# Seven-product tiles in the memory layers and in the last layer of a fused two-block model

### What is the reference?

```python
def memory_cross_attention(h, mem, wq, wkv, wo):     # h, mem: 256 x 1024; 4 heads of 256
    q = (h @ wq).reshape(b, s, MEM_HEADS, MEM_HEAD_DIM)
    kv = (mem @ wkv).reshape(b, m, 2, MEM_HEADS, MEM_HEAD_DIM)
    k, v = kv[:, :, 0], kv[:, :, 1]
    sc = einsum('bqhd,bkhd->bhqk', q, k) * MEM_HEAD_DIM ** -0.5
    o = einsum('bhqk,bkhd->bqhd', softmax(sc), v).reshape(b, s, D_MODEL)
    return o @ wo                                    # wo: 1024 x 1024
...
h = layer_norm(ALPHA * h + xa, ln_g[l, 1], ln_b[l, 1])
...
def odd_mixer(h, w_in, pool_w, pool_scale, w_out):
    u, gate = split(h @ w_in, [POOL_WIDTH])          # w_in: 1024 x 4096
    y = multiscale_pool(u, pool_w, pool_scale)       # 4 windows, then 4 groups of 512 x 512
    return (y * silu(gate)) @ w_out                  # w_out: 2048 x 1024
...
x = x + rmsnorm(y, post_norm[layer])
```

### What was edited?

In the memory layers the second key tile, the first value tile and both query tiles go through `seven_products`, and the output product through a new `seven_rows`; in the last layer, entry tiles 2 and 3, all four gate tiles and the last product's four tiles do. Where `by_token` is set the tokens are the stationary operand and a product takes 256 columns; else the weights are, and it takes 128. The copies of `hT` in the memory layer move from VectorE to ScalarE. The block sums of each tile, the token sums, and the recombination are new work of VectorE and ScalarE.

TensorE's list:

```diff
 
                 pe.wait_ge(*emptied((("memT", l), KD - 2)))
                 memT_at = lambda kk, t: memT[:, kk, t * P:(t + 1) * P]
-                for c in range(2):
-                    product_T(("kT", l, c), lambda kk: memT[:, kk, :], KD)
-                product(("v0", l), memT_at, KD, [512], KD)
+                product_T(("kT", l, 0), lambda kk: memT[:, kk, :], KD)
+
+                def memT_half(j, t):
+                    return lambda k: memT_at(KD // 2 * j + k, t)
+                seven_products(("kT", l, 1), memT_half, mem_sums, mem_tile_sums[1], first=True)
+                seven_products(("v0", l), memT_half, mem_sums, mem_tile_sums[0], by_token=True)
                 pe.wait_ge(*L.next("normed", 2))
-                transpose_rows(("hT", "mem", l), lambda t, kk: h[:, t, kk * P:(kk + 1) * P], KD)
-
-                pe.wait_ge(*emptied((("hT", "mem", l), KD - 2)))
-                for c in range(2):
-                    product_T(("qT", l, c), lambda kk: hT[:, kk, :], KD)
-                pe.wait_ge(*emptied(("qT", l, 1)))
+                transpose_rows(("hT", "mem", l), h_at, KD)
+                pe.wait_ge(*emptied((("hT", "mem", l), 2)))
+                seven_products(("qT", l, 0), hT_half, mem_sums, mem_tile_sums[1], first=True,
+                               second=lambda: pe.wait_ge(*emptied((("hT", "mem", l), KD - 2))))
+                seven_products(("qT", l, 1), hT_half, mem_sums, mem_tile_sums[0])
 
                 last_v = product_in_steps(("v", l), memT_at, KD, [512], 2)
 
                 def values(i):
                     def v(j):
+                        if (i, j) == (0, 0):
+                            pe.wait_ge(*emptied(("v0", l)))
                         if (i, j) == (MEM_HEADS // 2, 0):
                             pe.wait_ge(*emptied((("v", l), 0)))
                         return memory[:, j, i * MEM_HD:(i + 1) * MEM_HD]
                     return v
                 heads(("x", l), [([(hv[:, 2 * i + j, :], hv[:, 8 + 2 * i + j, :]) for j in range(2)],
-                                  values(i), MEM_HD, False) for i in range(MEM_HEADS)], last_v)
+                                  values(i), MEM_HD, False) for i in range(MEM_HEADS)], last_v,
+                      before=lambda i: pe.wait_ge(*emptied(("qT", l, i // 2))) if i in (0, 2) else None)
                 pe.wait_ge(*emptied((("x", l), "value", 3)))
...
-            def seven_products(name, c):
+            def seven_products(name, half, sums, bufs, by_token=False, first=False, second=lambda: None):
...
                 regions = {"Y": o[:, 0, 0:256], "Z": o[:, 1, 0:256], "W": w[:, 0:256], "V": v[:, 0:256]}
                 tile = weights[:, s, :].rearrange("p (k n) -> p k n", n=512)
-                t1, t2, t4 = tile_sums[c % 2]
+                t1, t2, t4 = bufs
...
                 def one(label, region, tokens, block, start):
                     if label not in (2, 4):
-                        jobs[name, "up", c, label] = jobs[name, "up", c]
-                    for i in range(2):
+                        jobs[name + (label,)] = jobs[name]
+                    out = regions[region]
+                    if by_token:
...
-                                     start=(start and (i, k) == (0, 0)),
+                            ins = mm(out, tokens(k), block[:, k, :], start=(start and k == 0),
                                      stop=(k == KD // 2 - 1), skip_group_check=True)
-                    end_late(ins, (name, "up", c, label))
-
-                def part(j, t):
-                    return lambda k: hT_at(KD // 2 * j + k, t)
+                    else:
+                        for i in range(2):
+                            for k in range(KD // 2):
+                                ins = mm(out[:, i * P:(i + 1) * P], block[:, k, i * P:(i + 1) * P], tokens(k),
+                                         start=(start and (i, k) == (0, 0)),
+                                         stop=(k == KD // 2 - 1), skip_group_check=True)
+                    end_late(ins, name + (label,))
 
                 def total(i):
-                    return lambda k: token_sums[:, i, k, :]
-                one(1, "Y", part(0, 0), tile[:, 0:4, 0:256], True)
-                one(2, "W", part(1, 0), tile[:, 4:8, 0:256], True)
...
                     pe.wait_ge(*L.next("token_sums_ready"))
                 one(5, "Z", total(0), t1, True)
-                one(4, "V", part(1, 1), t4, True)
+                one(4, "V", half(1, 1), t4, True)
                 pe.wait_ge(*L.next("first_kept"))
                 one(6, "Y", total(1), t2, False)
                 pe.wait_ge(*L.next("fifth_kept"))
                 one(3, "Z", total(3), tile[:, 4:8, 256:512], False)
                 pe.wait_ge(*L.next("sixth_kept"))
                 one(7, "Y", total(2), tile[:, 0:4, 256:512], False)
-                jobs[name, "up", c] = jobs[name, "up", c, 7]
+                jobs[name] = jobs[name + (7,)]
                 slot_owed[0] = f"slot{s}_used"
 
-            def dense_down(name):
...
+            def seven_rows(name, rows, sums, tokens_of, ready):
+
+                outs = rows_accumulators(name)
+                left, right = next_tile(), next_tile()
+                lt, rt = [weights[:, s, :].rearrange("p (r k n) -> p r k n", k=2, n=512) for s in (left, right)]
+                for i in (1, 2, 6, 5, 3, 7, 4):
+                    if i == 6:
+                        pe.wait_ge(*L.next(ready))
+                    for r in range(4):
+                        a11, a12, a21, a22 = [rows(2 * r + x, t) for t in range(NT) for x in range(2)]
+                        s1, s2, s3, s4 = [tokens_of[:, x, r, :] for x in range(4)]
+                        t1, t2, t4 = [t[:, r, :] for t in sums]
+                        tokens, block = {1: (a11, lt[:, r, 0, :]), 2: (a12, lt[:, r, 1, :]), 3: (s4, rt[:, r, 1, :]),
+                                         4: (a22, t4), 5: (s1, t1), 6: (s2, t2), 7: (s3, rt[:, r, 0, :])}[i]
+                        ins = mm(outs[i], tokens, block, start=(r == 0), stop=(r == 3))
+                    end_late(ins, (name, i))
+                    if i == 2:
+                        slot_owed[0] = f"slot{left}_used"
...
             def odd():
                 pairs.next = 0
-                entry(("dz",), ("dT",), lambda t, k: mergedA[:, t, k * P:(k + 1) * P], [512] * 4, "xn_ready")
+                entry(("dz",), ("dT",), lambda t, k: mergedA[:, t, k * P:(k + 1) * P], [512] * 2, "xn_ready")
                 u = big_flat[:, 0:4096].rearrange("p (t n) -> p t n", t=NT)
+                for c in range(2, 4):
+                    seven_products(("dz", c), hT_half, odd_sums, odd_tile_sums[c % 2], by_token=True, first=(c == 2))
                 for c in range(4):
-                    product_T(("dgT", c), lambda k: hT[:, k, :], KD)
+                    seven_products(("dgT", c), hT_half, odd_sums, odd_tile_sums[c % 2])
                 pe.wait_ge(*L.next("window_landed", 16))
-                pe.wait_ge(*emptied((("dz",), 3)))
+                pe.wait_ge(*emptied(("dz", 3)))
...
+                for c in range(2):
+                    banks_of = [begin(pairs, ("do", c), late=True), None, begin(banks, ("do", c, "third"), late=True),
+                                begin(banks, ("do", c, "last"), late=True)]
+                    first, second, third, last = banks_of[0][:, 0, :], banks_of[0][:, 1, :], banks_of[2], banks_of[3]
+                    outs = {1: first[:, 0:256], 2: first[:, 256:512], 6: second[:, 0:256], 5: second[:, 256:512],
...
+                        for k in range(4):
+                            k1, k2 = 8 * half + k, 8 * half + 4 + k
+                            a11, a12, a22 = odd_T[:, k1, 0:P], odd_T[:, k2, 0:P], odd_T[:, k2, P:T]
+                            s1, s2, s3, s4 = [do_sums[half][x][:, k, :] for x in range(4)]
+                            tokens, block = {1: (a11, tile[:, k, 0:256]), 2: (a12, tile[:, 4 + k, 0:256]),
+                                             3: (s4, tile[:, 4 + k, 256:512]), 4: (a22, t4[:, k, :]),
+                                             5: (s1, t1[:, k, :]), 6: (s2, t2[:, k, :]), 7: (s3, tile[:, k, 256:512])}[i]
+                            ins = mm(outs[i], tokens, block, start=(i in (1, 6, 3, 7) and half == 0 and k == 0),
+                                     stop=(half == 1 and k == 3), skip_group_check=True)
+                        return ins
+
+                    if c == 0:
+                        for half in range(2):
...
+                                if i in (1, 2):
+                                    pe.wait_ge(*emptied(("pw", 2 * half + i - 1)))
+                                if i == 6:
+                                    pe.wait_ge(*L.next("do_sums_ready"))
+                                ins = one(i, half)
+                                if half == 1:
+                                    end_late(ins, ("do", c, i))
```

(244 more changed lines are left out.)

157 lines of the change are left out of this document (95 added, 62 removed).

### What did one profiled run look like?

One profiled execution on the slowest core, in us unless ns is written; L12 is line 12 of the kernel. 1 busy time (PEld: TensorE's weight loads), 2 busy tenths in 40 slices (PEclk: granted clock), 3 DMA queues, 4 the chain that ended last, 5 costly groups with the idle time before them and its releaser, 6 DMA issues.

```text
span 2196.0 us, 28345 instructions
## 1 busy us (share of the span) xinstructions
PE 2135.4 (97%) x12800; PEld 1211.3 (55%) x12800; DVE 609.6 (28%) x1190; ACT 285.9 (13%) x607; POOL 64.9 (3%) x70
## 2 busy tenths in 40 slices
PE   7999999999999999989999999999999899999998
PEld 3887665997468766753333324333333544854883
DVE  2413212456631241141101002001000498331021
ACT  1242001111113310110000000000000133420000
POOL 0000000000000000000000000000000035000000
PEclk9999999999999999989999999999999999999999
DMA  7523532544334245056999997899999732235240
GB/s 285 220 77 148 197 133 89 200 162 165 136 133 184 84 173 205 1 211 241 399 384 399 393 403 312 324 385 401 383 405 397 293 115 109 103 124 220 77 154 19
DMA packets 37996, 485.47 MB, mean 221 GB/s; under 512 B 4288, under 2 KB 4320, under 8 KB 6768
## 3 DMA queue, kind: packets, MB, share of 16 engines
q1 hardware_dynamic: 34544, 465.70, 53.2%
q0 software_dynamic: 3328, 17.90, 2.0%
HBM read 482.53 MB, written 1.05 MB: 220 GB/s over the span
## 4 chain that ended last, share of the span: by engine, by line
PE 95%; DVE 2%; DMA 1%; ACT 1%; issue 0%; DVEq 0%; SPq 0%
PE bank L352 49%; PE pair L352 46%; DMA weights<-in_w_in 0%; DVE att L1465 0%; DMA weights<-in_moe_down 0%; DMA norm_par<-in_norms 0%; DVE hT L1465 0%; ACT hT L2407 0%; DVE att L2183 0%; ACT big L2391 0%; DVE stats L1517 0%; DVE h L1526 0%; DVE big L1465 0%; DVE h L1524 0%; DVE big L2165 0%
## 5 line engine op out<-in xcount | busy, mean ns | idle before, releaser
L352 PE MATMUL bank<-weights,att 128*32 128x512 f32 (+1 forms) x4228 | 459.6, 593 | 0.0
L352 PEld LDWEIGHTS bank<-weights,att 128*32 128x32 f32 (+1 forms) x4228 | 135.8, 110 | 307.4 <-issue 307.4
L352 PE MATMUL pair<-weights,big 128*32 128x512 f32 (+1 forms) x1718 | 289.9, 592 | 2.3 <-issue 2.2
L352 PE MATMUL bank<-hT,weights 128*128 128x256 f32 (+1 forms) x1104 | 231.3, 368 | 0.0
L352 PEld LDWEIGHTS bank<-hT,weights 128*128 128x128 f32 x1104 | 197.1, 190 | 31.5 <-issue 8.0
L352 PE MATMUL pair<-hT,weights 128*128 128x256 f32 (+1 forms) x1168 | 201.6, 334 | 4.8 <-DVE hT L1465 3.9
L352 PEld LDWEIGHTS pair<-weights,big 128*32 128x32 f32 (+1 forms) x1718 | 105.6, 124 | 174.8 <-issue 174.3
L352 PEld LDWEIGHTS pair<-hT,weights 128*128 128x128 f32 x1168 | 182.4, 192 | 23.6 <-DVE hT L1465 4.4
L352 PE MATMUL pair<-weights,hT 128*128 128x512 f32 (+1 forms) x448 | 191.3, 588 | 3.2 <-DMA weights<-in_w_in 1.7
L1860 DVE TENSOR_TENSOR big<-head_gain,bank 128x256 f32<-128x256 f32 x66 | 27.8, 421 | 423.9 <-ACT head_gain L2554 423.9
L352 PEld LDWEIGHTS pair<-weights,hT 128*128 128x128 f32 x448 | 85.6, 192 | 104.7 <-issue 101.0
(11 more groups left out here) (350 smaller groups left out, 1646.0 us busy)
## 6 DMA issues: line engine op xcount, KB each, us to landing
weights<-in_moe_up SPq DMA_DIRECT2D x88, 2048.0 KB, 11.5
weights<-in_moe_down SPq DMA_DIRECT2D x40, 2048.0 KB, 11.0
weights<-in_w_in SPq DMA_DIRECT2D x18, 2048.0 KB, 8.2
weights<-in_ffn_up SPq DMA_DIRECT2D x11, 2048.0 KB, 7.3
weights<-in_even_in SPq DMA_DIRECT2D x10, 2048.0 KB, 8.0
weights<-in_mem_wkv SPq DMA_DIRECT2D x8, 2048.0 KB, 7.3
weights<-in_odd_in SPq DMA_DIRECT2D x8, 2048.0 KB, 7.3
norm_par<-in_norms POOLq DMA_DIRECT2D x10, 1024.0 KB, 7.2
```

What stands on the lines that cost most here:

```text
L352: ins = pe.matmul(o, lhsT, rhs, **flags)
```

### How fast was the old version?

| what | before |
|---|---|
| median of three runs | 2198.94 us (2198.59 to 2198.97) |
| the profiled execution's own time | 2197.76 us |
| its span | 2196.0 us |
| TensorE busy | 2135.4 us (97%) |
| VectorE busy | 609.6 us (28%) |
| ScalarE busy | 285.9 us (13%) |
| share of TensorE in the chain that ended last | 95% |
| mean DMA rate | 221 GB/s |
| granted TensorE clock, mean | 0.992 |

### What happened to the run time?

The edit hardly moved the run time (-0.16%).

| what | before | with the change |
|---|---|---|
| median of 20 runs each, us | 2197.77 (2194.18 to 2200.48) | 2194.91 (2190.04 to 2196.46) |
| the profiled execution's own time, us | 2197.76 | 2190.04 |
| its span, us | 2196.0 | 2188.3 |
| TensorE, VectorE busy, us | 2135.4, 609.6 | 2109.9, 760.4 |
| granted TensorE clock, mean | 0.992 | 0.987 |

The ratio is 0.9984, with a 95% interval of 0.9978 to 0.999: 3.5 us faster, where 16 us were forecast. The profiled execution is among the quickest of the 20, so its span shows 7.7 us less than before and not 3.5. The 20 times lie in two groups, eight from 2190.0 to 2191.8 us and twelve from 2194.5 to 2196.5 us, and the trace is of the first.

The account below looks back on a forecast made before the run. TensorE, busy 97% of the span, was taken to set the end: 34 us of its work saved, less 11, 8, 2.4, 1.3 and 1.5, plus 6 back, gives 16 us, so 2183 us, 8 in 10 between 2175 and 2192.

Parts of the forecast that it names:

- the waits of both memory layers: Memory layers: TensorE stalls 5.5 us twice at the keys, 11 us, plus 4 us a layer in the heads, 8 us.
- The saving on TensorE: All converted tiles, six per memory layer and ten in the last: 1.4 or 1.7 us a tile, 34 us altogether.
- Queries and hT: Memory layers: query tiles save 1.4 us each; ScalarE's hT copies and no last-query-tile wait give 3 us a layer.
- The stall at the second key tile: Memory layers: VectorE's sums start after the first key tile's copy, 9 us against 3.6 us of products; TensorE stalls 5.5 us.
- The heads: Memory layers: VectorE gets 2.5 us of weight sums per head; last heads lack filler, so 4 us a layer charged.
- The way to a slower kernel that it named: Heads: VectorE's sums delay each of eight by 4 us, 32 not 8; 8 us lost, 2207 us; slower 0.04.
- The last layer: Ten tiles: gates save 1.4 us each, entry tiles 1.7 each, last product 6.5; less 2.4 and 1.3 us: 11.7.
- its stall between the column halves: Last product: second half waits for two tile sums, 10 us plus 1.2 of adds, against 8.7 of products: 2.4 us.
- the longer end: End of the kernel, behind the last product: three short adds lengthen it by 1.3 us.
- VectorE's price for a sum: A converted tile's block sums on VectorE: four linked operations of 1.22 us each, 4.9 us a tile.
- The sum: Whole kernel: 34 - 11 - 8 + 6 - 2.4 - 1.3 - 1.5 = 16 us saved, so 2183 us.
- query sums and rows: Extra cost of the query sums and rows: 1 to 2 us, entered as 1.5 us in the total.

### Why was the prediction wrong?

The forecast was 2183 us, 16 us less than before; 3.5 us were measured, outside its range of 2175 to 2192 us. The main cause: in the memory layers TensorE waits for sums that VectorE makes too late. The prediction priced these waits too low, because it left out that TensorE then works for a while at half clock (1.2 instead of 2.4 GHz), and because it sized the wait in the last heads too small. It set 19 us for the waits of both memory layers where the traces show 28, and nothing for the 3 us that followed in the dense layer and the router. With the change in the memory layers alone the kernel was 5.7 us slower than before. With the whole change, and VectorE making two sets of these sums earlier in its list, it was 28 us faster than before.

- **The saving on TensorE, forecast at 34 us.** Right as far as the stages show it. A converted tile of 128-token products repeats every 12.5 us. The output product fell from 27.57 to 24.14 us (3.5 forecast). The last layer fell from 194.38 to 182.21 us with a new wait of 2.7 us in it, so its tiles saved 14.9 us (15.5 forecast).
- **Queries and hT.** Right: with ScalarE copying hT and no wait for the last query tile this part fell from 33.09 to 27.14 us, 6.0 us; 2.8 + 3 us a layer were forecast.
- **The stall at the second key tile, forecast at 5.5 us a layer.** VectorE starts this tile's sums only after its copy of the first key tile, and TensorE waits for them. The wait was sized right, 5.47 us, but not its price: the part with the keys and first values grew by 4.1 and 4.6 us though its tiles save 3.1, so the stall cost 7.2 us in memory layer 0 and 7.7 in the other. At the end of the wait the granted clock was down at 1.2 GHz, and a product took 3.39 us instead of 1.95. When the sums were made ahead of the first key tile's copy, 7.1 us came back in memory layer 0, and the kernel took 2178.94 us. The Trainium skill, "TensorE: Matmul & The Clock Gate", section "What's actually happening", says that the slow clock is the default state and that activity lifts it. This trace agrees, with its granted clock of 0.56 to 0.58 (stretches of 2 us) just after the wait and 1.00 behind it.
- **The heads, forecast at 4 us a layer.** This term was sized too small: 6.3 us in memory layer 0 and 6.6 in the other. The waits of TensorE in this part came to 7.0 us in memory layer 0 (0.91 + 5.28 + 0.84) against 2.4 before (1.58 + 0.79), 4.7 more; the other 1.7 us is half clock. The longest comes from 1.3 us of token sums and 2.5 us of weight sums that stand ahead of the scaling of the last head's probabilities. With the weight sums moved out of the last two heads, the wait fell to 2.77 us and the kernel took 2184.41 us.
- **What the prediction had no term for.** The dense layer, untouched, took 1.7 us more because the clock fell behind a wait of 2.22 us that was there before. The router stage took 1.6 us more: the wait for the second row tile's norm grew from 1.57 to 2.73 us, as the rows' last additions and norms now end later behind the output product, and the transposes behind it took 1.97 us instead of 1.53.
- **The way to a slower kernel that it named.** It had VectorE's sums delay each of the eight heads by 4 us, 32 us in all. The heads lost 13 us in all, and only in the last two heads of each layer, where no filler stands. So the kind of loss was right and its place in part; the size lay between the 8 us that the prediction charged and the 32.
- **The last layer, forecast at 11.7 us.** Changed alone, it made the kernel 8.3 us faster, with an interval of 5.5 to 11, so this term was about 3 us too high in the median. In the trace it was near: its stall between the column halves was 2.7 us (2.4 forecast) and the longer end 1.5 us (1.3 forecast). In one trace, however, the clock fell behind that stall and took 3 us more.
- **VectorE's price for a sum, 1.22 us for 1024 elements.** Right: the four operations on a tile's blocks took 1.22 to 1.23 us each. The Trainium skill, "VectorE: DVE Perf Modes", section "The TRN2 errata — SBUF-src ops pay a fixed extra latency per instruction", has (N + 151) / 0.96 ns for a float32 addition of N elements, which gives an estimate of 1224 ns; the trace agrees with it, also for subtractions.
- **The sum.** The forecast gave the memory layers a gain of 4 us; measured alone they cost 5.7 us. Of this gap of 10 us the traces show, beyond the priced waits: half clock and longer waits in the two key parts (1.7 and 2.2 us) and in the heads (2.3 and 2.6 us), the dense layer 1.7 and the router 1.6 us, 12 us together, less the 1.5 us that the forecast had set aside for query sums and rows. The rest of the difference between forecast and result is the last layer's 3 us.

What stays open: whether the clock falls behind a wait of 2 to 3 us differs from place to place and from kernel to kernel, and no run here says when. The change's own runs spread from 2190 to 2196 us, and only a run at the lower end was traced.

### What carries over to other kernels?

When a bound engine hands work to an idle one, price the sums where they stand in the helper's list, not by the helper's busy share: VectorE was 28% busy, and yet two places where its list had copies or sums in the wrong order cost 28 us, more than the 25 us that the memory layers' tiles and the moved copies of hT gave in the same trace. Put such sums ahead of any step that waits for TensorE's latest result, and out of the part of a loop that has no filler. And price a wait of TensorE of several microseconds at its length plus what the half clock behind it costs, here some 1.5 to 2 us behind the waits of 5.3 and 5.5 us, and up to 3.1 us at one place.

### What did the runs show of the hardware?

- The granted clock fell to 1.2 GHz behind waits of 5.3 and 5.5 us in all traces that have them, and behind waits of 2.2 to 2.8 us in some places and traces and not in others: the same 2.68 us was followed by products of 1.99 us in one trace and 3.78 us in another.
- Products with 128 streamed columns ran almost as well as those with 256: 1.79 us from start to start for eight matmuls of 128 columns, 1.73 us for four of 256. The seven-product tile takes 12.5 us in the first form and 12.1 us in the second.
